# Odd-layer attention: one head at a time, or two heads side by side on the halves of the array

### What is the reference?

```python
def neighbourhood_latent(q, k, v, k_ctx, v_ctx, rpb):
    ...
        bias = rpb[:, r_off[None, :, None] + (NA_ROWS_MAX - 1), col_off[:, None, :] + (NA_COLS - 1)]
        s_loc = jnp.einsum('bqhd,brqchd->bhqrc', q_r, k_band).astype(F32) + bias.astype(F32)[None]
        s_ctx = jnp.einsum('bqhd,bkhd->bhqk', q_r, k_ctx).astype(F32)
        s = jnp.concatenate([s_ctx, s_loc.reshape(bn, h, GRID_W, wr * NA_COLS)], axis=-1)
        p = jax.nn.softmax(s, axis=-1).astype(v.dtype)
        ...
        return (jnp.einsum('bhqk,bkhd->bqhd', p_ctx, v_ctx)
                + jnp.einsum('bhqrc,brqchd->bqhd', p_loc, v_band))
...
    y_lat = neighbourhood_latent(q_l, k_l, v_l, k_c, v_c, rpb) @ w_out
```

### Which lines change?

A unit is now two heads (a pair) and one block of 128 queries; there are 32 units, with the pair as the outer loop. Q is no longer padded with zeros: the two heads of a pair lie on the two halves of the partitions, and the scores of one head use 64 rows of the array, each head with a PSUM bank of its own. VectorE adds the bias of both heads and takes both maxima in one instruction each. The transposed probabilities of one head are copied by VectorE, those of the other by ScalarE. In the product with V, V is the stationary operand, 64 columns for each head, and the probabilities move, 128 columns at a time; the result has features on partitions. The inverse sums are spread over the partitions by a small matmul with the identity, copied by ScalarE, and multiplied in by VectorE, which writes the reordered result for the output projection at once; the transposes of the results and `rows_dve` are gone. The bias is loaded once for each pair (three kinds of window), into a part of the work buffer that Q no longer needs. In the diff a cut stands for removed lines that are in the listing above.

```diff
--- before.py
+++ after.py
@@ -2012,26 +2012,24 @@
         U_MOE[1] = len(stream)
         AO = region(0, KT * AW, "p (k t) -> p k t", k=KT)
-        QO = region(7168, OH * LAT, "p (h t) -> p h t", h=OH)
+        QO = region(7168, KT * LAT, "p (c t) -> p c t", c=KT)
         KO = region(15360, KT * AW, "p (c t) -> p c t", c=KT)
         VO = region(22528, 7 * D, "p (m n) -> p m n", m=7)
         XNO = region(22528, NT * D, "p (t d) -> p t d", t=NT)
         OJUNK = region(15360, 2 * D, "p (b d) -> p b d", b=2)
-        BIAS = region(0, 4 * 1024, "p (q h n) -> p q h n", q=4, h=4)
-        OP = region(4096, 2 * 512, "p (b n) -> p b n", b=2)
-        OPT = region(5120, 2 * 512, "p (b n) -> p b n", b=2)
+        BIAS = region(11264, 2 * 1536, "p (b k n) -> p b k n", b=2, k=3)
+        OP = region(0, 4 * 512, "p (b e n) -> p b e n", b=2, e=2)
+        OPT = region(2048, 4 * 512, "p (b e n) -> p b e n", b=2, e=2)
         OPROD = region(0, 4 * 512, "p (b n) -> p b n", b=4)
-        OB = region(29696, 2 * 512, "p (b n) -> p b n", b=2)
-        YR = region(15360, KT * LAT, "p (k t) -> p k t", k=KT)
+        RB = region(29696, 2 * 512, "p (b n) -> p b n", b=2)
+        YR = QO
         OSUM, OINV, ONEG = region(30720, 64), region(30784, 64), region(30848, 4)
         FING = region(31100, D)
-        YO = QO
-        o_zero, o_da, o_ac, o_vmm, o_yt, o_yc = (sem(n) for n in ("o_zero", "o_da", "o_ac", "o_vmm", "o_yt", "o_yc"))
-        o_bias = [sem(f"o_bias{s}") for s in range(4)]
-        GB0 = ITEMS
-        GO0 = NT
-        OITEMS = LT * OH
-        SBANK = [0, 1, 2]
+        o_da, o_ac, o_vmm = (sem(n) for n in ("o_da", "o_ac", "o_vmm"))
+        oa_add, oa_r, oa_rb = (sem("oa_" + n) for n in "add r rb".split())
+        o_bias = [sem(f"o_bias{s}") for s in range(2)]
+        UNITS = KT * LT
+        G0, R0 = ITEMS, NT
         def v_cols(m):
@@ -2076,13 +2074,9 @@
                         mm.then_inc(o_vmm, 1)
         def oproj_act(act):
-            act.wait_ge(o_zero, 1)
             for c in range(KT):
                 act.wait_ge(w_free, U_OQ + c + 1)
-                for par in range(2):
-                    r = slice(64 * par, 64 * par + 64)
-                    last = nc.scalar.activation(QO[r, 2 * c + par, :], ps[r, c % 4, :], ACT.Copy, scale=HD ** -0.5)
-                last.then_inc(o_ac, 1)
+                nc.scalar.activation(QO[:, c, :], ps[:, c % 4, :], ACT.Copy, scale=HD ** -0.5).then_inc(o_ac, 1)
             for m in range(7):
                 if m < 6:
                     act.wait_ge(o_vmm, 2 * m + 2)
@@ -2103,117 +2097,148 @@
                 nc.vector.tensor_copy(VO[:, m, 0:512], ps[:, 2 * (m % 2), :]).then_inc(o_da, 1)
+        def half(e):
+            return slice(64 * e, 64 * e + 64)
         def oatt_pe(pe):
             pe.wait_ge(o_da, KT + 7)
             pe.wait_ge(o_ac, KT + 7)
             def scores(n):
-                if n >= 3:
...
-                pe.wait_ge(gq_exp, GB0 + n + 1)
                 if n >= 2:
-                    pe.wait_ge(gq_pta, GB0 + n - 1)
-                for c in range(4):
-                    tr = pe.transpose(ps[:, 3 + n % 2, c * P:(c + 1) * P], OP[:, n % 2, c * P:(c + 1) * P], IDENT)
+                    pe.wait_ge(gq_exp, G0 + 2 * n - 2)
+                c, j = n // LT, n % LT
+                b = 2 * (n % 2)
+                for first, col in ((0, 0), (CTX + j * P, CTX)):
+                    for e in range(2):
+                        mm = pe.matmul(ps[:, b + e, col:col + 256], QO[half(e), c, j * P:(j + 1) * P],
+                                       KO[half(e), c, first:first + 256], start=True, stop=True)
+                mm.then_inc(gq_s, 1)
+            def turn(n, e):
+                pe.wait_ge(gq_exp, G0 + 2 * n + e + 1)
+                if n >= 1:
+                    pe.wait_ge((gq_ptd, gq_pta)[e], G0 + n)
+                for i in range(4):
+                    tr = pe.transpose(ps[:, 4 + e, i * P:(i + 1) * P], OP[:, n % 2, e, i * P:(i + 1) * P], IDENT)
                 tr.then_inc(gq_tr, 1)
             def values(n):
-                j, h, g = n // OH, n % OH, n // 8
-                pe.wait_ge(gq_pta, GB0 + n + 1)
-                if n % 8 == 0 and g >= 2:
-                    pe.wait_ge(gq_o, GO0 + g - 1)
-                for c in range(4):
-                    m = c if c < 2 else CT + j + c - 2
-                    mm = pe.matmul(ps[:, 5 + g % 2, n % 8 * HD:(n % 8 + 1) * HD], OPT[:, n % 2, c * P:(c + 1) * P],
-                                   VO[:, m, h * HD:(h + 1) * HD], start=(c == 0), stop=(c == 3))
+                c, j = n // LT, n % LT
+                pe.wait_ge(gq_ptd, G0 + n + 1)
+                pe.wait_ge(gq_pta, G0 + n + 1)
+                if j == 0 and c >= 2:
+                    pe.wait_ge(gq_o, R0 + c - 1)
+                for i in range(4):
+                    m = i if i < 2 else CT + j + i - 2
+                    for e in range(2):
+                        mm = pe.matmul(ps[half(e), 6 + c % 2, j * P:(j + 1) * P],
+                                       VO[:, m, (2 * c + e) * HD:(2 * c + e + 1) * HD],
+                                       OPT[:, n % 2, e, i * P:(i + 1) * P], start=(i == 0), stop=(i == 3))
                 mm.then_inc(gq_pv, 1)
-            def turn_heads(g):
-                pe.wait_ge(gq_o, GO0 + g + 1)
-                if g >= 1:
-                    pe.wait_ge(o_yc, g)
-                for i in range(4):
-                    tr = pe.transpose(ps[:, 7, i * P:(i + 1) * P], OB[:, g % 2, i * P:(i + 1) * P], IDENT)
-                tr.then_inc(o_yt, 1)
+            def spread(c, n):
+                pe.wait_ge(gq_rinv, R0 + c + 1)
+                pe.wait_ge(gq_pta, G0 + n)
+                for j in range(LT):
+                    for e in range(2):
+                        i = 8 * c + 2 * j + e
+                        mm = pe.matmul(ps[half(e), 5, j * P:(j + 1) * P], bc(OINV[:, i:i + 1], [P, HD]), IDENT,
+                                       start=True, stop=True)
+                mm.then_inc(oa_r, 1)
             scores(0)
             scores(1)
-            for n in range(OITEMS + 3):
-                if n + 2 < OITEMS:
+            for n in range(UNITS):
+                c, j = n // LT, n % LT
+                turn(n, 0)
+                if j == 1 and c >= 1:
+                    spread(c - 1, n)
+                if n + 2 < UNITS:
                     scores(n + 2)
-                if n < OITEMS:
-                    turn(n)
-                if 1 <= n <= OITEMS:
+                if n >= 1:
                     values(n - 1)
-                if n >= 10 and n % 8 == 2:
-                    turn_heads(n // 8 - 1)
+                if j == 1 and c >= 1:
+                    pe.wait_ge(oa_rb, c)
+                turn(n, 1)
+            values(UNITS - 1)
+            spread(KT - 1, UNITS)
         def oatt_dve(dve, step):
-            def heads_out(g):
...
-                    .then_inc(o_yc, 1)
+            def turned(n):
+                dve.wait_ge(gq_tr, G0 + 2 * n + 1)
+                if n >= 2:
+                    dve.wait_ge(gq_pv, G0 + n - 1)
+                nc.vector.tensor_copy(OPT[:, n % 2, 0, :], ps[:, 4, :]).then_inc(gq_ptd, 1)
+            def inverse(c):
+                dve.wait_ge(gq_exp, G0 + 8 * c + 8)
+                nc.vector.reciprocal(OINV[:, 8 * c:8 * c + 8], OSUM[:, 8 * c:8 * c + 8]).then_inc(gq_rinv, 1)
+            def heads_out(c):
+                dve.wait_ge(oa_rb, c + 1)
+                dve.wait_ge(gq_pv, G0 + LT * c + LT)
+                nc.vector.tensor_tensor(YR[:, c, :].rearrange("p (r x) -> p x r", r=8),
+                                        ps[:, 6 + c % 2, :].rearrange("p (x r) -> p x r", r=8),
+                                        RB[:, c % 2, :].rearrange("p (x r) -> p x r", r=8), ALU.mult).then_inc(gq_o, 1)
+            for n in range(UNITS):
+                c, j = n // LT, n % LT
+                kind = (0, 1, 1, 2)[j]
+                dve.wait_ge(gq_s, G0 + n + 1)
+                if j == 0:
+                    dve.wait_ge(o_bias[c % 2], 16 * (c // 2 + 1))
+                b = 2 * (n % 2)
+                loc = ps[:, b:b + 2, CTX:512]
+                nc.vector.tensor_tensor(loc, loc, BIAS[:, c % 2, kind, :].rearrange("p (e n) -> p e n", e=2), ALU.add) \
+                    .then_inc(oa_add, 1)
+                dve.wait_ge(oa_add, n + 1)
+                if n >= 2:
+                    dve.wait_ge(gq_exp, G0 + 2 * n - 2)
+                nc.vector.tensor_reduce(ONEG[:, b:b + 2], ps[:, b:b + 2, :], AX, ALU.max, negate=True).then_inc(gq_max, 1)
+                if n >= 1:
+                    turned(n - 1)
+                if j == 0 and c >= 1:
+                    inverse(c - 1)
+                if j == 3 and c >= 1:
+                    heads_out(c - 1)
+            turned(UNITS - 1)
+            inverse(KT - 1)
+            heads_out(KT - 1)
         def oatt_act(act):
+            def turned(n):
+                act.wait_ge(gq_tr, G0 + 2 * n + 2)
```

(73 more changed lines are left out.)

### What does the profiler show before the change?

One profiled execution on the slowest core, in us unless ns is written; L12 is line 12 of the kernel. 1 busy time (PEld: TensorE's weight loads), 2 busy tenths in 40 slices (PEclk: granted clock), 3 DMA queues, 4 the chain that ended last, 5 costly groups with the idle time before them and its releaser, 6 DMA issues.

```text
span 2621.1 us, 31425 instructions
## 1 busy us (share of the span) xinstructions
PE 2159.6 (82%) x13016; PEld 1113.8 (42%) x13016; DVE 698.7 (27%) x1289; ACT 462.1 (18%) x1025; POOL 169.9 (6%) x156
## 2 busy tenths in 40 slices
PE   5998999963686949999999968998999487777774
PEld 0643666643686423333333324544895222222221
DVE  1106332268857151111001112000552500000001
ACT  1113221167521011000000012000551100000001
POOL 0000000011111000111111010000000000000000
PEclk8998999975768979999999989999999699999997
DMA  8225432023202337999999961102212399999996
GB/s 335 85 96 192 143 115 70 9 74 98 73 18 107 134 143 298 390 392 392 388 388 386 384 235 49 56 25 84 69 41 90 128 400 415 415 414 415 414 415 237
DMA packets 113955, 564.30 MB, mean 215 GB/s; under 512 B 13552, under 2 KB 26352, under 8 KB 64672
## 3 DMA queue, kind: packets, MB, share of 16 engines
q1 hardware_dynamic: 102080, 522.55, 51.1%
q0 software_dynamic: 10416, 34.58, 4.8%
q10 hardware_dynamic: 1328, 5.24, 0.5%
HBM read 532.87 MB, written 29.46 MB: 215 GB/s over the span
## 4 chain that ended last, share of the span: by engine, by line
PE 63%; DMA 22%; DVE 9%; ACT 2%; issue 2%; SPq 1%; POOL 0%; DVEq 0%; ACTq 0%; POOLq 0%
PE ps L1805 14%; DMA work_sb<-expert_w_up 7%; PE ps L1569 5%; PE ps L1813 5%; DMA work_sb<-expert_w_gate 5%; DMA work_sb<-expert_w_down 5%; PE ps L458 4%; PE ps L2071 4%; PE ps L754 3%; PE ps L643 2%; PE ps L2049 2%; PE ps L2058 2%; PE ps L241 2%; PE ps L2134 2%; DMA ring_sb<-expert_w_up 2%
## 5 line engine op out<-in xcount | busy, mean ns | idle before, releaser
L1805 PE MATMUL ps<-work_sb 128*32 128x512 f32 (+1 forms) x2304 | 364.9, 600 | 74.2 <-DMA work_sb<-expert_w_gate 32.7
L1805 PE MATMUL ps<-ring_sb,work_sb 128*32 128x512 f32 (+1 forms) x2304 | 365.0, 605 | 66.5 <-DMA ring_sb<-expert_w_up 31.0
L1805 PEld LDWEIGHTS ps<-work_sb 128*32 128x32 f32 (+1 forms) x2304 | 114.5, 120 | 306.9 <-issue 306.5
L1805 PEld LDWEIGHTS ps<-ring_sb,work_sb 128*32 128x32 f32 (+1 forms) x2304 | 109.4, 121 | 293.7 <-issue 275.9
L1913 DVE TENSOR_TENSOR work_sb<-ps,work_sb 128x512 f32<-128x512 f32 x32 | 20.6, 687 | 663.3 <-PE ps L1813 334.1
L1569 PE MATMUL ps<-ring_sb,work_sb 128*128 128x512 f32 x320 | 139.6, 599 | 2.7 <-DVE work_sb L2199 1.9
L1884 ACT ACTIVATE work_sb<-ps 128x1024 f32<-128x1024 f32 x16 | 16.4, 1023 | 605.9 <-PE ps L1805 305.9
L241 PE MATMUL ps<-ring_sb,sT_sb 128*32 128x512 f32 x384 | 99.5, 677 | 25.3 <-DMA ring_sb<-ada_w 25.2
L1964 POOL DMA_INDIRECT hl_rows<-work_sb x32 | 45.6, 1425 | 971.3 <-DVE work_sb L1927 872.0
L458 PE MATMUL ps<-ring_sb,work_sb 128*128 128x512 f32 (+1 forms) x288 | 105.9, 530 | 0.9 <-DVE work_sb L353 0.9
L1813 PE MATMUL ps<-ring_sb,work_sb 128*32 128x512 f32 x768 | 101.4, 598 | 0.0
(11 more groups left out here) (363 smaller groups left out, 2796.3 us busy)
## 6 DMA issues: line engine op xcount, KB each, us to landing
work_sb<-expert_w_gate SPq DMA_DIRECT2D x64, 1024.0 KB, 10.0
ring_sb<-expert_w_gate SPq DMA_DIRECT2D x64, 1024.0 KB, 11.2
ring_sb<-expert_w_up SPq DMA_DIRECT2D x64, 1024.0 KB, 16.1
work_sb<-expert_w_up SPq DMA_DIRECT2D x64, 1024.0 KB, 14.0
ring_sb<-expert_w_down SPq DMA_DIRECT2D x64, 1024.0 KB, 13.6
work_sb<-expert_w_down SPq DMA_DIRECT2D x64, 1024.0 KB, 12.7
ring_sb<-ada_w SPq DMA_DIRECT2D x96, 512.0 KB, 5.7
ring_sb<-wout SPq DMA_DIRECT2D x16, 512.0 KB, 7.6
```

The costliest lines, as they stand in the source:

```text
L1805: mm = pe.matmul(ps[g:g + wide, bank + n, :], lat_src[:, k, g:g + wide], us[e][:, n * 512:(n + 1) * 512], start=(k == 0), stop=(k == KT - 1))
```

### How long did it take before?

| what | before |
|---|---|
| runs, us | 2626.12, 2611.97, 2619.45 (median 2619.45) |
| span of the profiled execution, us | 2621.1 |
| TensorE matmul busy, share of the span | 82% |
| VectorE, ScalarE busy, share of the span | 27%, 18% |
| DMA, mean over the span | 215 GB/s |
| chain that ended last | PE 63%, DMA 22%, DVE 9% |

### Faster or slower?

The edit saved 1.5% of the run time.

The kernel now takes 2579.54 us (median of 4 runs, 2578.06 to 2580.94) against 2617.27 us for the kernel before (4 runs, 2611.97 to 2626.12): a recorded ratio of 0.9847 with a 95% interval of 0.9826 to 0.9869. By the two medians it is 37.7 us less, a ratio of 0.9856.

What follows compares the result with a forecast made beforehand. The prediction took TensorE to bound attention: 32 us gained in its body, about 6 at its start and about 2 at its end, so 2619 - 40 = 2579 us, range 2556 to 2600.

Steps and rivals of the forecast that it cites:

- The body's gain: Attention's body: 32 pairs at 3.4 us each, 109 us, against 32 x 4.4 = 141, a gain of 32 us.
- Scores: Attention's score matmuls: the halves overlap, so a pair takes 8 x 0.133 = 1.06 us instead of 1.84.
- Product with V: Attention's 16 instructions a pair on column halves: 0.9 to 1.3 us, against 1.68 before.
- Transposes: Attention's transposes on TensorE: stay at 0.88 us a pair.
- Spreading the inverses and changing forms: Attention's TensorE work: 0.3 us a pair allowed for spreading the inverses and changing the array's form.
- VectorE was to come close: Attention's body: two items at 1.21 us and a 0.70 us copy make about 3.0 us a pair on VectorE.
- Start: Attention's start: the bias no longer waits for the projections' end, so about 6 of 8.7 us without matmuls go.
- End: Attention's end: last transposes and reordering go, a longer last unit comes, about 2 us net gain.
- What follows moves up whole: After attention: output projection and the experts' weights by DMA start when attention ends, so all of it moves up.
- The other side: Attention's body: halves don't overlap, a pair takes 6.4 us, kernel near 2675 us; slower by over 0.5% given 0.04.

### Why the prediction came out right, and which of its terms were off

The main cause of the measured outcome is that the two heads of a pair run on two halves of TensorE's array at the same time, in the one stage that TensorE bounds. With both heads' scores put on the same 64 rows, the same eight instructions took 1.92 us a pair instead of 1.06 and the kernel 2610.05 us instead of 2579.54; with both products with V put on the same 64 columns they took 1.89 us instead of 1.02 and the kernel 2607.25 us. So either one undone costs about 30 us. The two were not undone together; as an estimate from these blocks, a pair would then take 1.92 + 1.89 + 1.02 = 4.83 us on TensorE against 4.40 before, so without the overlap the new form would be the slower one.

- Forecast: 2579 us (2556 to 2600), measured 2579.54 us. The forecast took 40 us off 2619: 32 in attention's body, 6 at its start, 2 at its end. The traces show 33.4, 3.7 and 0.8, 37.9 in all, and the medians 37.7 off 2617.27. That the median fell on the forecast to within 1 us is partly luck: the terms were off by up to 2.3 us each, two prices were right for another reason than the one given, and executions vary by some us.
- The body's gain, forecast 32 us: 33.4. The forecast counted pairs alone, 4.40 us against 3.4. A pair now costs 3.47 us, so pairs give 32 x 0.93 = 29.8 us; most of the rest are the transposes of the results, 0.45 us after every eight items, seven of which stood in the body before. The forecast named only the last of these, under the end.
- Scores, forecast 1.06 us a pair: 1.06, by luck. The price was 0.133 us an instruction, read from an earlier line of the kernel whose matmuls use 64 rows as well. That line stands for three blocks of 32 instructions, 3.72, 4.35 and 4.74 us long: the first ran at a granted clock of 1.00 throughout, 0.116 us an instruction, and the other two began at 0.50 (the level of 1.2 GHz). So the price held some of the lower clock, which the body of attention does not have, and too little for the change of the array's form (from the whole array to halves of its rows or columns, and back), which came once in 32 instructions there and comes once in eight here. In the body two instructions at a time take 4 x 0.216 = 0.86 us, and the other 0.20 come with the change of form.
- Product with V, forecast 0.9 to 1.3 us: 1.02, of which 8 x 0.109 = 0.87 are matmuls, two at a time, and 0.15 the change of form. The forecast rested on 0.26 us for an instruction of the experts with 64 columns, from a stretch that began at a granted clock of 0.50; the next 32 of them, at 1.00, took 7.04 us, 0.22 each. Making V the stationary operand gains nothing by itself: on one half the product took 1.89 us a pair, the change of form included, against 2 x 0.84 = 1.68 before.
- Transposes, forecast to stay at 0.88 us: they took 1.02. This is a step that failed, if a small one. Before, transposes stood between full-array matmuls; now forms alternate. With the transposes of a unit parted into two blocks, so that there is one more change and nothing else added, the unit grew by 0.16 us. With 0.20 at the scores, 0.15 at the product with V and 0.14 here, the three changes in a unit cost about 0.5 us by this estimate, some 16 us over 32 units.
- Spreading the inverses and changing forms, allowed 0.3 us a pair: the spreading alone adds 13.88 - 4 x 3.10 = 1.48 us in four units, 0.37 each, since it first waits for a copy on ScalarE; the changes of form come on top, inside the blocks above. The pair then costs 3.47 us, forecast 3.4.
- VectorE was to come close, at about 3.0 us a pair (the forecast's own terms, 2 x 1.21 + 0.70, make 3.1). It was busy for 75.34 of 93 us, which is 2.8 us of the 3.47, and did not bound.
- Start, forecast 6 us of the 8.7 without matmuls: mis-sized. Of the 8.7 us 4.0 are left. The first exponential comes 5.5 us earlier after the projections, as the bias is there, but the first product with V only 3.7: between the two TensorE now has 5.36 us of transposes and scores instead of 3.61, as the first units are two heads each. Much of this ran at a granted clock of 0.50 in both kernels: before, the clock fell at about 1833.5 us within a gap of 8 us without matmuls and rose at about 1840.3; after, it fell at about 1828 us, at the end of a gap of 3 us, and rose at about 1831.4. Also not forecast: the bias, loaded early, holds up another transfer well before attention, which lands 13.7 us after its issue instead of 9.6; with the bias loaded late the stage took 127.6 us instead of 119.5, and counted from that transfer the early load gained 6.1 us of these 8.
- End, forecast 2 us: 0.8 by the chain. The transposes of the last results and the reordering went (3.4 us before), but the spreading, its copy and the scaling now stand there (2.6 us). The last three units, without scores to do, wait 0.59 us each for ScalarE's copy, which is counted in the body.
- What follows moves up whole: forecast so, and from the start of the output projection to the end it took 636.2 us against 638.4. The 2.1 us in between were not forecast: the output projection took 55.22 us instead of 56.91, as the granted clock stayed at 1.00 where it had fallen to 0.50 for some 3 us. This was seen in one execution of the kernel before. That the stage's 37.9 us and the 37.7 us of the medians agree so well is therefore partly chance: the shorter output projection and the held-up transfer nearly cancel.
- The other side, 2675 us without any overlap, did not come about, and was too high: it priced the product with V at 3.36 us a pair, and on one half it took 1.89. Taking the overlap from one product at a time cost 30.5 and 27.7 us, so without any the estimate is about 2638 us.

The Trainium skill says in TensorEngine Tiling (Array Packing), Key Properties, that tiles operate independently and may work in parallel; the 1.06 us against 1.92 us here agree. The same section of the Trainium skill says that a change of the tiling mode drains TensorE; the 0.16 us of the added change agree with that.

### What carries over to other kernels?

Where TensorE bounds a stage and a matmul fills half of the rows or columns, put two independent ones on the two halves and price them as two at a time; then add a price for each change of form (0.14 to 0.20 us here) and order the work so that blocks of one form stand together. Take a price per instruction from a stretch at one granted clock: the mean over three blocks here was 0.133 us, and 0.116 in the one at a granted clock of 1.00 throughout. Check what the same instructions cost on one half before crediting the smaller shape. A load that is started early to leave the critical path is not free: look at which other transfer is under way at that time (here one landed after 13.7 us instead of 9.6).

### What did the runs show that was not expected?

- Close interleaving was not needed for the scores: four instructions of one half followed by four of the other took 1.07 us, as if interleaved, and 1.92 when nothing could overlap. With eight and eight for the product with V, only 0.38 of 0.87 us of overlap remained (1.51 us, against 1.02 interleaved and 1.89 on one half). In the traces the second head's first matmul started with the first head's first behind four instructions, and with its fifth of eight behind eight. So work for the other half was reached behind about four instructions, not behind eight. The scores use halves of the rows and the product halves of the columns, and their instructions differ in length (0.216 and 0.109 us), so it is not shown that the count alone decides.
- With the second head's transposes put ahead of the product with V, two opposite effects (one more change of form, 0.16 us a unit, and one wait less at each spreading and in the last units) left the time where it was, 2579.24 us; only the chain showed that both were real.
- The stage behind the changed one became shorter as well: the output projection took 56.91 us in the one profiled execution of the kernel before, where the granted clock fell to 0.50 for 3 us, and 55.22 us at a granted clock of 1.00 in all seven kernels with the new attention.
